# A different interleaving of heavy and light expert steps in the expert layer of a decoder trunk

**Profiler page.** How to read it: one execution, slowest core, us unless ns; L and a number is a source line. 1 busy time by engine, 2 the same in 40 slices (tenths; PEclk the granted TensorE clock), 3 DMA queues, 4 the chain that set the end, 5 groups by cost and what they waited for, 6 DMA issues and landing times.

```text
span 1347.2 us, 17501 instructions
## 1 busy us (share of the span) xinstructions
PE 1316.7 (98%) x6684; PEld 1094.6 (81%) x6685; DVE 1120.5 (83%) x1037; ACT 941.3 (70%) x879; POOL 103.0 (8%) x67
## 2 busy tenths in 40 slices
PE   8999999999999999999999999999999999999995
PEld 6898888887898778888888888888888888888873
DVE  5767655556766999999999999999999999999987
ACT  4645444444654777788787887888878788888875
POOL 1140000000231100100001000000000001000020
PEclk9999999999999999999999999999999999999998
DMA  9434655553423799999999999999999999999993
GB/s 354 186 104 165 226 189 188 190 188 129 186 96 141 291 365 382 406 408 419 411 400 420 417 413 404 415 418 395 416 420 405 418 405 408 416 421 415 408 421 132
DMA packets 63029, 437.47 MB, mean 325 GB/s; under 512 B 7231, under 2 KB 7409, under 8 KB 11746
## 3 DMA queue, kind: packets, MB, share of 16 engines
q1 hardware_dynamic: 58896, 423.23, 78.6%
q0 software_dynamic: 3904, 13.06, 2.6%
q10 hardware_dynamic: 146, 0.07, 0.0%
HBM read 430.04 MB, written 6.29 MB: 324 GB/s over the span
## 4 chain that ended last, share of the span: by engine, by line
PE 86%; DVE 8%; ACT 2%; DMA 1%; issue 1%; DVEq 0%; SPq 0%; ACTq 0%
PE ps L2117 34%; PE ps L2141 19%; PE ps L2237 8%; DVE w_lo L405 4%; PE ps L1805 4%; PE ps L2257 4%; PE ps L1820 4%; PE ps L1908 3%; PE ps L2246 2%; PE ps L1782 2%; PE ps L2133 1%; ACT w_hi L400 1%; DMA raw<-in_stream 1%; DVE spare_w L405 1%; PE ps L2177 1%
## 5 line engine op out<-in xcount | busy, mean ns | idle before, releaser
L405 DVE TENSOR_TENSOR w_lo<-raw,w_hi 128x2048 fp32r<-128x2048 f32 x313 | 715.3, 2303 | 125.2 <-ACT w_hi L400 124.2
L400 ACT ACTIVATE w_hi<-raw 128x2048 fp32r<-128x2048 f32 x315 | 599.8, 1917 | 162.1 <-PE ps L2117 66.2
L2117 PE MATMUL ps<-w_hi,xT_hi 128*128 128x512 f32 x564 | 224.0, 397 | 0.5 <-DVE xT_lo L1406 0.5
L2117 PE MATMUL ps<-w_lo,xT_hi 128*128 128x512 f32 x564 | 220.1, 390 | 0.0
L2117 PE MATMUL ps<-w_hi,xT_lo 128*128 128x512 f32 x564 | 219.5, 389 | 0.0
L405 DVE TENSOR_TENSOR spare_w<-raw,spare_w 128x2048 fp32r<-128x2048 f32 x85 | 194.5, 2288 | 9.8 <-ACT spare_w L400 9.6
L400 ACT ACTIVATE spare_w<-raw 128x2048 fp32r<-128x2048 f32 x85 | 163.0, 1918 | 18.5 <-PE ps L2141 16.0
L2117 PEld LDWEIGHTS ps<-w_lo,xT_hi 128*128 128x128 f32 x564 | 105.9, 188 | 22.8
L2117 PEld LDWEIGHTS ps<-w_hi,xT_hi 128*128 128x128 f32 x564 | 106.0, 188 | 21.5 <-DVE xT_lo L1406 0.7
L2117 PEld LDWEIGHTS ps<-w_hi,xT_lo 128*128 128x128 f32 x564 | 106.1, 188 | 20.8
L2141 PE MATMUL ps<-w_hi,aT_hi 128*128 128x512 f32 x288 | 114.0, 396 | 2.6 <-DVE w_lo L405 2.1
(11 more groups left out here) (352 smaller groups left out, 1979.6 us busy)
## 6 DMA issues: line engine op xcount, KB each, us to landing
raw<-in_stream SPq DMA_DIRECT2D x400, 1024.0 KB, 7.7
outs<-work POOLq DMA_DIRECT2D x5, 512.0 KB, 8.1
gain<-in_gains POOLq DMA_DIRECT2D x4, 512.0 KB, 5.5
h<-in_x SPq DMA_DIRECT2D x2, 512.0 KB, 6.7
raw<-in_stream SPq DMA_DIRECT2D x2, 512.0 KB, 6.3
tokens<-big POOLq DMA_DIRECT2D x2, 512.0 KB, 3.8
outs<-work POOLq DMA_DIRECT2D x4, 256.0 KB, 6.8
out<-work SPq DMA_DIRECT2D x4, 256.0 KB, 2.9
```

Of the source, the lines that this page charges most:

```text
L400: nc.scalar.activation(home(n, 0), raw[:, n % RAW, :], ACT.Copy).then_inc(hi_done, 1)
L405: nc.vector.tensor_tensor(home(n, 1), raw[:, n % RAW, :], home(n, 0).bitcast(F32), ALU.subtract).then_inc(lo_done, 1)
L2117: last = nc.tensor.matmul(ps[:, 4 + s, :], (xT_hi, xT_lo)[xp][:, k, x * P:(x + 1) * P], w((n + half), wp, kk * 512, (kk + 1) * 512), start ...
```

**Old kernel.**

| | before |
|---|---|
| median of 3 runs | 1348.58 us (1347.03 to 1348.58) |
| profiled execution, its own time | 1349.01 us |
| its span in the profile | 1347.2 us |
| PE (matmul) busy | 1316.7 us, 98% |
| VectorE busy | 1120.5 us, 83% |
| ScalarE busy | 941.3 us, 70% |
| HBM | 430.04 MB read, 6.29 MB written |
| from 1220 to 1280 us: PE, VectorE, DMA | 59.47 us, 57.28 us, 411 GB/s |
| from 1310 to 1347 us: PE, VectorE, DMA | 19.71 us, 27.57 us, 160 GB/s |

**Task.**

```python
def moe_swiglu(h, router, eg, eu, ed):
    ...
    logits = (t @ router).astype(jnp.float32)
    top_v, top_i = lax.top_k(logits, TOP_K)
    top_w = jax.nn.softmax(top_v, axis=-1)
    ...
    for e in range(N_EXPERTS):
        out = out + combine[:, e:e + 1] * swiglu(t, eg[e], eu[e], ed[e]).astype(jnp.float32)
```

**Change tried.** Only the order of steps changes. Both strings hold 35 heavy and 21 light steps. Their first 32 steps are the same, as are the last three.

```diff
-TURNS = "hhhhhlhhlhhlhhlhlhhlhhlhhlhhlhhlhhlhhlhhlhlhhlhlhhlhllll"
+TURNS = "hhhhhlhhlhhlhhlhlhhlhhlhhlhhlhhlhlhhlhhlhlhhlhlhlhlhhlll"
```

**After the run.** The edit hardly moved the run time (+0.17%).

The kernel after took 1351.34 us (median of 20 runs, 1349.92 to 1354.83), the kernel before 1349.25 us in the same comparison (20 runs, 1347.03 to 1351.57). The ratio is 1.0017, 95% interval 1.0010 to 1.0024: slower by about 2 us, small but clear of the noise. "Before" and "after" stand for the kernels with the old and the new order of steps. The profiled execution of after took 1352.19 us with a span of 1350.1 us.

A forecast was written before the change was run, and what follows sets the result against it. The prediction took PE to bound the expert layer up to about 1280 us. It summed 1348.6 plus 4 to 5 us of VectorE's wait, less about 1 us from the earlier copy, to 1352 us, range 1345.5 to 1358.

The forecast's parts named there:

- PE's work is unchanged: Expert layer: counts of heavy and light steps stay, so PE's sum stays and step 53's gate and up begin nearly unmoved.
- The last return moves by one step: End of the expert layer: ACT's copy of the last return, at 1286.01 us before, comes 14.5 us later, near 1300.5.
- From the copy to the landed fetch: Last return: fourth fetch issued 15.9 us after the copy, landing 14.1 us later; 4 to 6 us faster, 1325 or 1326.
- The stream gains a lead: Weight stream before the last three steps: two heavy steps give 1 to 3 us, credited only where VectorE doesn't wait.
- VectorE waits 4 to 5 us: Ahead of the low parts of the last units: VectorE waits 4 to 5 us, and everything behind the addition moves along.
- Less about 1 us from the earlier copy: In the sum for the kernel's end: about 1 us taken off for an earlier copy.
- The strongest way to the other side: End of the kernel: fetches land by 1320 us, nothing waits, end 3 to 4 us earlier, 1345; no separate chance given.

**Why the prediction was right, and which terms were off.**

The main cause of the 2 us: the last heavy expert ends one step later, so its sum is copied out at 1301.79 instead of 1286.01 us, the rows fetched back land at 1323.9 us, and VectorE, which adds them ahead of the low parts of the last weight units, stands idle for 7.47 us where it did not wait before. The first addition starts 2.96 us later, of which 1.23 us were there before the two orders differ, and the 26.2 us behind it are the same. With the return alone one step later, in the old order, the kernel took 1353.15 us against 1348.68. With the new order and the additions moved behind the last splits it took 1346.60 us. With the new order's dense alternation kept, but the last heavy expert ending where it did, it took 1349.24 us against 1349.07.

- **PE's work is unchanged.** Right: 1316.7 and 1316.9 us busy, and the groups of matmuls at 7.31, 5.44, 1.73 and 10.99 us (11.00 before). That the alternation would starve PE was the rival in the experiments, and the run that kept the dense alternation of steps 32 to 49, with the last return where it was before, showed none of it: 1349.24 us.
- **The last return moves by one step, 14.5 us, to 1300.5 us.** Right: 15.8 us, to 1301.79, and 14.55 us when the 1.23 us from before the change are taken off.
- **From the copy to the landed fetch 30 us, less 4 to 6 us as the stream thins out; landed at 1325 to 1326 us.** Right in mechanism, undersized: it took 1323.9 - 1301.8 = 22.1 us, so 7.9 us less. The issues took longer (the fourth went out 16.75 us after the copy, 15.9 before), but the fourth fetch landed after 5.4 us instead of 14.1.
- **The stream gains a lead of 1 to 3 us, from two heavy steps ahead of the last three.** Undersized, and mostly of another cause: VectorE was ready 4.5 us earlier, or 5.7 us counted from a write (of step 30) that stands before the orders differ. The prediction had missed that the late write and fetches are also out of the weights' way. With the return alone one step later, in the old order, VectorE was ready 5.0 us earlier by the same count, and its waits of 1.47 us between the last splits shrank to 0.4 us. That leaves about 0.7 us for the order of steps, from one execution of each kernel.
- **VectorE waits 4 to 5 us.** It waited 7.47 us, since it came earlier than I had thought. For the end just the landing counts, not the length of the wait, and the fetches landed 1 to 2 us earlier than forecast.
- **Less about 1 us from the earlier copy.** No row carried this term: the copy came 15.8 us later and not earlier. It happened to stand in for a part of the earlier landing, so that the sum came near by luck to that extent. Forecast were 3.4 us more than 1348.6, measured 2.1 us (2.9 us between the two profiled executions, 1.7 us without the part from before the change). The kernel was expected to be slower by over 0.2% with a chance of 0.58; at 0.17% it fell within 0.2%, which had 0.28.
- **The strongest way to the other side, fetches landed by 1320 us and a gain of 3 to 4 us.** It did not happen, but a gain lay behind the wait: once the additions no longer held up the splits, the new order, late return included, gained 4.5 us on the old one with the same placement (1346.60 against 1351.14 us).

The prediction had no word on what happens when the copy is made earlier, and my expectation of that run failed: 9.1 us earlier at the copy gave 1.9 us at the addition and 1351.03 us in all. The fetches then ran beside the weight stream and the fourth took 13.3 us instead of 5.4; with half of the last six weight units left out it took 7.7 us, and the kernel 1345.57 us. The Trainium skill ("DMA: Bandwidth & Descriptors", section "Issuing engines are not separate DMA queues") says that transfers started by different engines run on the same 16 DMA engines and interleave. These runs agree: the fetches issued by GpSimd and the stream issued by SyncE slow each other. The fourth fetch took 13.3 us beside the stream and 5.4 us near its end, and VectorE's waits for the streamed weights fell from 1.47 to 0.4 us when the write and the fetches went out later.

So neither the earlier copy nor the new order helped as long as the additions stood where they did. In the new order with the early copy the DMA engines moved 410 to 426 GB/s from 1300 to 1320 us, and the fetched rows landed at 1322.05 us, still behind the 1320.99 us at which the kernel before began to add. The Trainium skill ("Perfetto Trace Analysis", section "Roofline") gives about 435 GB/s as the aggregate of a core's 16 DMA engines; the trace agrees, as the busiest stretch read here (a fortieth of 1255 to 1351 us in the new order) shows 434.

A way that was not tried lies in the program. The first two additions use only the first and the third of the four fetches, but every addition waits for one count that is full when all four have landed. In the new order the first fetch was issued at 1311.35 us and landed after 7.6 us, 5 us ahead of the fourth. With a count for each fetch, and the first and third issued first, the additions might have started earlier; no run shows by how much.

**What to carry to other kernels.**

When a reordering lets one chain end later, look for what is returned or fetched at its end and at which point of which in-order engine it is needed; a slack of 5 us is gone with one step of 15 us. If it does wait, put the work that needs the late transfer behind the work that doesn't, on the same engine, or the gain of everything else ends in that wait: here the move gained 4.7 us. Where nothing waits, leave it: the same move cost 2.5 us in the old order. Moving a small transfer forward into a saturated stream bought little here, 0.3 us for a copy 9.1 us earlier. And when one execution of each kernel is compared by its rows, first look how far apart they are before the change begins; here that was 1.23 us of 2.96.

**What the runs showed of the hardware.**

- The same indirect fetch took 14.1 us from issue to landing in the middle of the weight stream (before), 13.3 us beside it (new order with the copy early), 7.7 us with half of the last six units left out, and 5.4 us when the stream was nearly over (after). I had expected a gain of 4 to 6 us for the whole chain, and got 8.7 us on this one transfer.
- TensorE's clock follows such a wait. In after PE was busy for 1.31 of the 10 us from 1320 to 1330 us, at a granted clock of 0.58 (0.83 in before). It had stood idle for 9.16 us. The first matmul behind that wait took 0.79 us, where the one behind a wait of 0.85 us at full clock took 0.47, and the next ones started 0.43 us apart instead of 0.23. That fits the lower level of 1.2 GHz against 2.4:

```profile
1320.00:1330.00 10.00, 1.31 (x3) 1.12 (x4) 6.05 (x4) 0.99 (x2) 0.00 (x0) 0.58 0.26 94
```

```profile
1328.68 0.79 PE L2257 MATMUL ps<-w_hi,aT_hi 128*128 128x512 f32 x1 [9.16 <-DVE w_lo L405]
```

The first row is the busy time of the engines in that stretch of after (length, then PE, PE's weight loads, VectorE, ScalarE and GpSimd with their counts, granted clock, DMA share, GB/s), the second the timeline of PE. It cost little here, because VectorE and not PE set the pace behind the wait: from the first addition to the end both kernels took 26.2 us. With the additions moved behind the splits in the new order it cost more. The last eight matmuls, behind a wait of 3.85 us, took 3.44 us instead of 2.11, and VectorE waited for them.
